# Dilated attention layer: two head pairs to a step instead of one

### Which function is being tuned?

```python
proj = jnp.matmul(h, w_in_c[j])
qkv = proj[..., :3 * DIL_WIDTH].reshape(B, S, 3, DIL_GROUPS, DIL_HEADS, HEAD_DIM)   # 3 groups, 16 heads of 64
for g, (window, dil) in enumerate(((128, 1), (512, 4), (2048, 16))):
    qg, kg = apply_rope(qkv[:, :, 0, g], ang_1d), apply_rope(qkv[:, :, 1, g], ang_1d)
    og, lg = dilated_group_attention(qg, kg, qkv[:, :, 2, g], dil, window // (2 * dil))
wts = softmax(lses)                       # over the groups
branch = sum(wts * outs)
mem_out = memory_attention(qm, mk, mv)    # 4 heads, 256 memory tokens
y = jnp.concatenate([branch, mem_out], -1) * jax.nn.silu(gate)
h = layer_norm(ALPHA * h + y @ w_out[i], ln_g[i], ln_b[i])
```

### What was edited?

A step (called a double) now takes two pairs: the transposes of both pairs of the double before, the values of both, and the scores of the next two. A double stands ahead of every second weight unit instead of a step ahead of each. Each parity of pair has a set of banks of its own, (3, 6) or (4, 5), for scores and transposes alike, and odd pairs get a second place for the turned probabilities. On ScalarE the exponentials of both pairs come first and then the scalings of both; on VectorE both pairs' maxima, then both reciprocals. In the tail the four single steps become two doubles, and the last pairs are turned and multiplied together.

```diff
+        with nc.sbuf_tensor("turned_room", [P, 2, YT * S], F32) as turned_room:
+            pass
...
-        C_STEP = {("gates", n): n for n in range(4)}
-        C_STEP.update({("qk", 2, 1 + n): 4 + n for n in range(4)})
-        C_STEP.update({("v", 1, n): 8 + n for n in range(2)})
-        C_STEP.update({("qk", 3, n): 10 + n for n in range(4)})
-        C_TAIL = 14
+        C_DOUBLE = {("gates", 0): 0, ("gates", 2): 1, ("qk", 2, 0): 2, ("qk", 2, 2): 3, ("qk", 2, 4): 4, ("v", 1, 4): 5, ("qk", 3, 2): 6}
+        C_PAIR_BANK = ((3, 6), (4, 5))
...
+        def c_turned(q, par):
+            return turned_room[:, par, 6 * S:8 * S] if q % 2 else probT[:, par, :]
+        def c_xt_bank(c, g):
+            return (4, 5) if (c, g) == (3, 2) else C_TURN_BANK
...
 # TensorE
+                    def heads_turned(i):
+                        for q in (2 * i, 2 * i + 1):
+                            pair_turned(q)
+                        for q in (2 * i, 2 * i + 1):
+                            pair_values(q)
+                    def double(i):
+                        if i:
+                            heads_turned(i - 1)
+                        for q in (2 * i, 2 * i + 1):
+                            pair_scores(q)
                     def heads(*at):
-                        if at in C_STEP:
-                            q = C_STEP[at]
-                            if q >= 2:
-                                pair_values(q - 2)
-                            pair_scores(q)
-                            if q >= 1:
-                                pair_turned(q - 1)
+                        if at in C_DOUBLE:
+                            double(C_DOUBLE[at])
...
-                    q = C_TAIL
-                    pair_values(q - 2)
-                    pair_scores(q)
-                    pair_turned(q - 1)
+                    double(7)
                     gate_half(3, 2, 0)
                     residual(L, 0)
-                    pair_values(q - 1)
-                    pair_scores(q + 1)
-                    pair_turned(q)
                     gate_half(3, 2, 1)
-                    out_unit(L, li, 0, 8, 2, (0,))
-                    pair_values(q)
-                    pair_scores(q + 2)
-                    pair_turned(q + 1)
-                    out_unit(L, li, 0, 8, 2, (1,))
-                    out_unit(L, li, 0, 0, 4, (0,))
-                    pair_values(q + 1)
-                    pair_scores(q + 3)
-                    pair_turned(q + 2)
-                    out_unit(L, li, 0, 0, 4, (1,))
+                    out_unit(L, li, 0, 8, 2)
+                    double(8)
+                    out_unit(L, li, 0, 0, 4)
                     residual(L, 1, (0,))
-                    pair_values(q + 2)
-                    pair_turned(q + 3)
                     out_unit(L, li, 1, 8, 2, (0,))
                     out_unit(L, li, 1, 0, 4, (0,))
-                    pair_values(q + 3)
+                    heads_turned(8)
                     residual(L, 1, (1,))
...
 # ScalarE
+                    def double(i):
+                        if i:
+                            for q in (2 * i - 2, 2 * i - 1):
+                                pair_turned(q)
+                        round_weights((L, "s", 2 * i + 1, 1), NEAR)
+                        for q in (2 * i, 2 * i + 1):
+                            pair_exp(q)
+                        for q in (2 * i, 2 * i + 1):
+                            pair_scaled(q)
+                        round_weights((L, "s", 2 * i + 1, 1), FAR)
...
+                        if u == 1:
+                            act.wait_ge(gate_read.sem, gate_read.at((L, "gate", 1)))
+                            nc.scalar.activation(flat2(gate[:, 0:4, :]), flat2(gate[:, 0:4, :]), ACT.Silu)
+                            nc.scalar.activation(flat2(gate[:, 8:10, :]), flat2(gate[:, 8:10, :]), ACT.Silu).then_inc(gate_ready.sem, gate_ready.next((L, "early")))
...
 # VectorE
+                    def double(i, out=None):
+                        if out:
+                            heads_out(*out, (0,))
+                        if i:
+                            pair_max(2 * i)
+                            pair_max(2 * i + 1)
+                        weights((L, "s", 2 * i + 1, 1))
+                        for q in (2 * i, 2 * i + 1):
+                            pair_recip(q)
+                        if out:
+                            heads_out(*out, (1, 2))
+                        weights((L, "s", 2 * i + 1, 1), FAR)
```

More of the change, by code:

```diff
@@ L1093, in turn @@
                                 pe.wait_ge(roped.sem, roped.at((L, c, g, b)))
-                            transposes((L, "xt", c, g, t), C_TURN_BANK[t],
+                            transposes((L, "xt", c, g, t), c_xt_bank(c, g)[t],
                                        [c_rot[:, b, m * P:(m + 1) * P] for m in (2 * t, 2 * t + 1) for b in range(NB)],
@@ L1108, in pair_scores @@
                         for par in range(2):
-                            if 4 + par in left:
-                                pe.wait_ge(*left[4 + par])
-                            left[4 + par] = (scores_read if kind == "m" else dve_read).after((L, "s", q, par))
+                            at = C_PAIR_BANK[q % 2][par]
+                            if at in left:
+                                pe.wait_ge(*left[at])
+                            left[at] = (scores_read if kind == "m" else dve_read).after((L, "s", q, par))
                         qs = slice(b * P, (b + 1) * P)
@@ L1116, in pair_scores @@
                                 if kind == "m":
-                                    m = nc.tensor.matmul(bank[4 + par][:, n * S:(n + 1) * S], c_qmT[rows, p, n * P:(n + 1) * P], mkT[rows, p, :],
+                                    m = nc.tensor.matmul(bank[C_PAIR_BANK[q % 2][par]][:, n * S:(n + 1) * S], c_qmT[rows, p, n * P:(n + 1) * P], mkT[rows, p, :],
                                                          start=True, stop=True)
@@ L1120, in pair_scores @@
                                     c0, c1, ks = ((0, S, slice(0, S)), (S, S + P, qs), (S + P, 512, qs))[n]
-                                    m = nc.tensor.matmul(bank[4 + par][:, c0:c1], cqT[rows, n, p % 4, qs], ckT[rows, n, p % 4, ks], start=True, stop=True)
+                                    m = nc.tensor.matmul(bank[C_PAIR_BANK[q % 2][par]][:, c0:c1], cqT[rows, n, p % 4, qs], ckT[rows, n, p % 4, ks], start=True, stop=True)
                                 if n == (1 if kind == "m" else 2):
@@ L1130, in pair_turned @@
                             cols = [b * S + k * P for k in range(2) for b in range(NB)] if C_PAIRS[q][0] == "m" else [k * P for k in range(4)]
-                            transposes((L, "t", q, par), C_TURN_BANK[par], [pr[:, c:c + P] for c in cols], act_read)
+                            transposes((L, "t", q, par), C_PAIR_BANK[q % 2][par], [pr[:, c:c + P] for c in cols], act_read)
                     def pair_values(q):
@@ L1150, in pair_values @@
                                     m = nc.tensor.matmul(bank[ob][64 * par:64 * par + 64, p * S:(p + 1) * S],
-                                                         mv[:, k, (2 * p + par) * DH:(2 * p + par + 1) * DH], probT[:, par, k * S:(k + 1) * S],
+                                                         mv[:, k, (2 * p + par) * DH:(2 * p + par + 1) * DH], c_turned(q, par)[:, k * S:(k + 1) * S],
                                                          start=k == 0, stop=k == 1)
@@ L1158, in pair_values @@
                                     m = nc.tensor.matmul(bank[ob][64 * par:64 * par + 64, at:at + P],
-                                                         cv[:, kb, g, h * DH:(h + 1) * DH], probT[:, par, k * P:(k + 1) * P],
+                                                         cv[:, kb, g, h * DH:(h + 1) * DH], c_turned(q, par)[:, k * P:(k + 1) * P],
                                                          start=k == 0, stop=k == 3)
                         m.then_inc(product_done.sem, product_done.next(c_out_key(L, q)))
-                    def heads(*at):
-                        if at in C_STEP:
-                            q = C_STEP[at]
-                            if q >= 2:
-                                pair_values(q - 2)
-                            pair_scores(q)
-                            if q >= 1:
-                                pair_turned(q - 1)
+                    def heads_turned(i):
[8 more added lines that the diff above has]
+                            pair_scores(q)
+                    def heads(*at):
+                        if at in C_DOUBLE:
+                            double(C_DOUBLE[at])
                     def qk_section(c):
@@ L1905, in pair_exp @@
                                 for b in range(NB):
-                                    ins = nc.scalar.activation(pr[:, b * S:(b + 1) * S], bank[4 + par][:, b * S:(b + 1) * S], ACT.Exp,
```

(51 more changed lines are left out.)

### What does the profiler show before the change?

The page is one execution under the profiler, slowest core; times in us unless marked ns, Lnnn a source line. Parts: engine busy times, 40 slices in busy tenths (PEclk is TensorE's granted clock), DMA queues, the critical chain, the costliest instruction groups (busy, mean ns, idle before and its releaser), DMA issues.

```text
span 1273.9 us, 19001 instructions
## 1 busy us (share of the span) xinstructions
PE 1241.0 (97%) x7448; PEld 1066.9 (84%) x7448; DVE 882.3 (69%) x1592; ACT 704.3 (55%) x1043; POOL 2.4 (0%) x8
## 2 busy tenths in 40 slices
PE   9999999999999999998999999999999999999997
PEld 8998888778888787877988987888888987888885
DVE  6686987784755736648567998757566998766655
ACT  5644578543467656575546576635444676644442
POOL 0000000000000000000000000000000000000000
PEclk9999999999999999999999999999999999999998
DMA  8445533546543354324354543555655543555561
GB/s 292 169 132 178 171 98 100 166 165 197 179 133 127 127 165 133 100 100 153 100 169 118 186 141 100 190 179 192 198 183 151 171 140 111 180 189 178 194 204 44
DMA packets 147118, 197.61 MB, mean 155 GB/s; under 512 B 4540, under 2 KB 102102, under 8 KB 147030
## 3 DMA queue, kind: packets, MB, share of 16 engines
q1 hardware_dynamic: 146902, 196.35, 47.8%
q0 software_dynamic: 128, 0.04, 0.0%
HBM read 195.33 MB, written 1.05 MB: 154 GB/s over the span
## 4 chain that ended last, share of the span: by engine, by line
PE 80%; DVE 11%; ACT 5%; issue 3%; DMA 0%; DVEq 0%; ACTq 0%
PE bank L519 18%; PE bank L521 17%; PE bank L520 17%; PE bank L1548 9%; PE bank L1549 5%; PE bank L607 4%; DVE w_low L2226 3%; DVE stat L2246 2%; PE bank L834 1%; ACT w_hi L1655 1%; PE bank L1121 1%; PE bank L1158 1%; PE bank L983 1%; DVE stat L2243 1%; DVE arena L2240 1%
## 5 line engine op out<-in xcount | busy, mean ns | idle before, releaser
L2226 DVE TENSOR_TENSOR w_low<-w_raw,w_hi 128x2048 fp32r<-128x2048 f32 (+5 forms) x189 | 409.0, 2182 | 92.7 <-ACT w_hi L1655 90.0
L1655 ACT ACTIVATE w_hi<-w_raw 128x2048 fp32r<-128x2048 f32 (+5 forms) x189 | 342.3, 1826 | 89.0 <-PE bank L521 67.9
L519 PE MATMUL bank<-w_hi,r_hi 128*128 128x512 f32 (+3 forms) x536 | 207.6, 387 | 1.5 <-DVE w_low L2226 1.3
L521 PE MATMUL bank<-w_hi,r_lo 128*128 128x512 f32 (+3 forms) x536 | 204.3, 381 | 0.0
L520 PE MATMUL bank<-w_low,r_hi 128*128 128x512 f32 (+3 forms) x536 | 204.0, 381 | 0.0
L1548 PE MATMUL bank<-h_both,w_hi 128*128 128x512 f32 x512 | 181.5, 398 | 0.2
L519 PE MATMUL bank<-w_hi,h_both 128*128 128x512 f32 (+3 forms) x464 | 178.0, 384 | 1.6 <-DVE h_both L2691 0.9
L521 PE MATMUL bank<-w_hi,h_both 128*128 128x512 f32 (+3 forms) x464 | 174.6, 376 | 0.0
L520 PE MATMUL bank<-w_low,h_both 128*128 128x512 f32 (+3 forms) x464 | 174.4, 376 | 0.0
L1549 PE MATMUL bank<-h_both,w_low 128*128 128x256 f32 x512 | 143.6, 280 | 0.0
L519 PE MATMUL bank<-h_both,w_hi 128*128 128x256 f32 x464 | 133.6, 288 | 1.3 <-DVE w_low L2226 1.2
(11 more groups left out here) (322 smaller groups left out, 1592.9 us busy)
## 6 DMA issues: line engine op xcount, KB each, us to landing
w_raw<-in_mlp_w SPq DMA_DIRECT2D x64, 1024.0 KB, 5.3
w_raw<-in_w_out SPq DMA_DIRECT2D x24, 1024.0 KB, 5.1
w_raw<-in_w_in_c SPq DMA_DIRECT2D x48, 512.0 KB, 4.5
w_raw<-in_w_in_c SPq DMA_DIRECT2D x18, 1024.0 KB, 5.0
w_raw<-in_w_in_a SPq DMA_DIRECT2D x12, 1024.0 KB, 7.1
w_raw<-in_w_in_b SPq DMA_DIRECT2D x12, 1024.0 KB, 5.2
w_raw<-in_w_in SPq DMA_DIRECT2D x8, 1024.0 KB, 5.2
w_raw<-in_w_out SPq DMA_DIRECT2D x8, 512.0 KB, 3.7
```

Source lines behind the costliest of these rows:

```text
L519: nc.tensor.matmul(o, lhs[0], rhs[0], start=start, stop=False)
L521: return nc.tensor.matmul(o, lhs[1], rhs[0], start=False, stop=stop)
L1655: nc.scalar.activation(w_hi[:, u % SPLIT_SLOTS, 0:kts * n], w_raw[:, u % RAW_SLOTS, 0:kts * n], ACT.Copy).then_inc(w_rounded.sem, w_rounde ...
L2226: v.tensor_tensor(w_lo(u, slice(0, m)), w_raw[:, u % RAW_SLOTS, 0:m], w_hi[:, s, 0:m].bitcast(F32), ALU.subtract)\
```

### What were the times without the change?

| | |
|---|---|
| median of 3 runs | 1275.9 us |
| the profiled execution | 1275.69 us, span 1273.9 us |
| PE busy | 1241.0 us (97%) |
| DVE busy | 882.3 us (69%) |
| ACT busy | 704.3 us (55%) |
| granted TensorE clock, mean | 0.997 |
| 350 to 580 us (steps of the dilated layer): PE, DVE, ACT busy | 225.08, 134.20, 146.27 us |
| chain that ended last | PE 80%, DVE 11%, ACT 5%, issue 3% |

### What happened to the run time?

Slower: a run takes 1.4% more time than it did.

The changed kernel takes 1293.35 us (median of 4 runs, 1292.61 to 1294.34) against 1276.01 us in the same comparison: a ratio of 1.0139, 95% interval 1.0127 to 1.0151. That is 17.3 us slower. The forecast was 1273.3 us.

A forecast was written before the change was run, and what follows sets the result against it. The prediction took TensorE to set the time in the dilated layer. Savings of 4.7 and 1.8 us less 4.1 us of new waits gave 2.4 us, 1273.5 us, put slightly lower at 1273.3 us, range 1269.5 to 1277.5.

The forecast's parts named there:

- 4.7 us of waits: Dilated layer, TensorE: waits for scaled probabilities (2.9 and 0.4 us) and the shared output bank (1.4 us) should go.
- 1.8 us of switching: Dilated layer, TensorE: eighteen steps become nine, each saving about 0.1 us on entering and as much on leaving.
- new waits for the copies out of PSUM: Values directly follow transposes, so TensorE runs into the copies: 0.46 us a double, nine times, 4.1 us lost.
- the premise that VectorE and ScalarE have slack in this layer: Dilated layer: TensorE, busy 225.08 of 230 us, sets the time; the others' order matters only where it waits.
- the comparison of about 11 us of weight units with a chain of some 7 us: Two weight units between scores and transposes outlast four tiles' exponentials and scalings, so the waits for scaled probabilities go.
- its strongest rival: ScalarE still rounding or scaling when transposes land: 1.1 us a double, 9.9 us, about 1279 us; slower by over 0.2%: 0.17.

The follow-up runs named there:

- run with mended orders: Changed kernel with the rotation waiting one unit ahead, no double rounding ahead of the copies, and all rounding before the exponentials: 1266.28 us.
- The two order edits that single steps allow: Kernel before, single steps, with the rotation waiting for one unit ahead and no rounding behind the fourth value half: 1276.59 us, ratio 0.9999.

### Why was the prediction wrong?

**What it said:** the doubles save 4.7 us of waits and 1.8 us of switching, cost 4.1 us in new waits for the copies out of PSUM, and the kernel comes to 1273.3 us, 2.6 us faster. A double is a step with two head pairs in place of one. Measured: 1293.35 us, 17.3 us slower.

**The main cause** is the order of work on ScalarE and VectorE. A unit of weights is rounded by ScalarE, then VectorE forms its low part, and only then can TensorE multiply with it. The change put ScalarE's weight rounding behind four exponentials and four scalings. VectorE's rotation waited for the low part of a unit whose rounding now came behind four copies; the four maxima waited behind the rotation, and the exponentials behind the maxima. The two engines waited for each other in turn while TensorE ran out of rounded weights. This is shown by undoing it: with the doubles on TensorE kept as they are and three edits to the other two engines' orders, the kernel took 1266.28 us, 27.1 us less than the changed kernel and 9.7 us less than before (ratio 0.9925, interval 0.9911 to 0.9940). Alone, the rotation waiting for one unit ahead instead of two gave 13.1 us, all rounding ahead of the exponentials 10.0 us, and no double rounding ahead of the copies 5.8 us. They add up to 28.9 us, so they overlap little.

**The step that failed** is the premise that VectorE and ScalarE have slack in this layer and that their order matters only where TensorE waits for them, and with it the comparison of about 11 us of weight units with a chain of some 7 us. The instructions of that chain took what was said: in the fourth double 6.2 us from the first maximum (414.19 us) to the end of the scalings (420.4). But the scores were done at about 408.2 us, so it took 12.2 us in all, and 6 us of them went before the first maximum began, behind the rotation. The probabilities were still ready in time, and TensorE's waits for them went. What came late was everything that stood behind this chain in the programs of the same two engines, the next weight rounding first. A busy share of 58% (VectorE, 350 to 580 us, before) was read as slack, though it says nothing on when an engine comes to an item. The Trainium skill, in "TensorE: Matmul & The Clock Gate", section "Architectural detail: the array is 16× 32×32, not 1× 128×128", calls ScalarE and VectorE strict FIFO; the timeline agrees, as the maxima of ready scores began 6 us late behind the rotation.

**The weights were left out of the sum.** The forecast had no term for them, because the kernel before never waited for a low part in this layer. After the change TensorE waited 8.1 us for them in four places. With all rounding ahead of the exponentials and no other edit this fell to 0.3 us, but TensorE then waited 6.0 us for the late rotation, which reads the banks that its products need, and the kernel was 10.0 us faster than the changed one.

**The new wait for copies** was set at 0.46 us for each double, 4.1 us in all. The row behind it (2.3 us, five times, in the layer ahead) counts waits of weight loads; the matmuls themselves waited 1.3 us there, once. The traces show two kinds. Where ScalarE was at hand it was small: with the orders mended the values waited 0.2 us in all, and their weight loads 1.6 us in six places. Where it was inside a rounding it was large: 3.6 us at the memory pairs, where two roundings of 3.7 us together stood ahead of the copies, and 1.3 us at 426 us, behind one rounding of 1.9 us. The forecast had named this as its strongest rival, with 1279 us for 1.1 us at every double. It came in these two places and not in nine; taking away the first of them gave 5.8 us.

**The clock** had no term either. TensorE idled 3.56 us at 471 to 475 us, and the granted clock was 0.50 in 475 to 480 us, half of full speed, 1.2 for 2.4 GHz; after a wait of 2.8 us it was 0.53 in 525 to 530 us. The same 7448 matmuls were busy for 4.7 us longer than before, and this with the 12.9 us of new waits is the 17.6 us between the two profiled spans. The clock cost more than these 4.7 us, because the doubles shorten TensorE's busy time by themselves. Against the run with mended orders, which has the same order on TensorE and no fall, the changed kernel's busy time is 9.5 us longer (1245.7 for 1236.2). The shortfall of the granted clock in 470 to 485, 525 to 535 and 575 to 585 us adds up to 8.7 us of time at full speed, a part of it while TensorE idled. So of the 27.1 us that the orders are worth, some 9 us are clock and 17.6 us idle time (45.8 for 28.2). The same page of the Trainium skill, section "What's actually happening", states these two levels and that the clock is the lower one after idling; this trace agrees, with 0.50 behind the 3.56 us of idling.

**What was right:** the doubles do remove what the forecast said, once the other engines keep up. In the run with mended orders TensorE's idle time is 28.2 us (span 1264.4 less 1236.2 busy) against 32.9 us before, 4.7 us less. That this equals the forecast's 4.7 us of old waits is in part luck: those fell from 4.7 us to none, and 0.5 us of new ones came. Its busy time is 4.8 us less, where 1.8 us had been put down for switching. One part of this can be read off. A quiet single step held up the weight products for 3.12 us (370.47 to 373.83 us less two cadences of 0.12), a double in the mended run 5.98 us (367.80 to 374.02, the same less), so a double saves 0.26 us, 2.3 us for nine. The rest may be short waits inside the transposes of single steps that count as busy: the transposes in 340 to 600 us took 29.2 us before and 26.9 us in the mended run. No run isolates it. The two order edits that single steps allow changed nothing there (ratio 0.9999, 0.9990 to 1.0008; their rounding stands ahead of the exponentials already), so it is the doubles that bring the 9.7 us.

### What carries over to other kernels?

When work is regrouped on the engine that sets the time, write down for each of the other engines the order of items between two groups, and find for each item what stands ahead of it; a chain's length is the sum along that order, with the waits on the other engine, and not the sum of its own instructions. Work that feeds the bottleneck (here the rounding of weights) goes ahead of a block that waits for the bottleneck's results, into time that the engine would idle away. A busy share of 54% or 68% is no measure of slack, and a change that came out slower may hold a gain: here 9.7 us behind a loss of 27.1 us.

### What did the runs show of the hardware?

The time lost to a stall of TensorE was more than the stall. A wait of 3.6 us was followed by a granted clock of 0.50 for 5 us and 0.90 for the next 5, some 3.5 us more at full speed with the 0.91 of the 5 us before. Taking the wait away gave 5.8 us, less than the 7 us of the two together; the waits for low parts rose by 0.9 us in that run.

The fall does not follow the length of one wait alone. In the run with all rounding ahead of the exponentials TensorE waited twice for the rotation, 2.99 us until 446.08 us and 3.04 us until 525.81 us. Behind the first the clock fell, behind the second it stayed full (granted clock behind POOL's busy time):

```profile
446.08 0.74 PE L526 MATMUL bank<-w_hi,h_both 128*128 128x512 f32 x1 [2.99 <-DVE split_t L2583]
...
445.00:450.00 5.00, 3.92 (x10) 3.11 (x11) 4.69 (x10) 0.00 (x0) 0.00 (x0) 0.66 0.00 0
525.00:530.00 5.00, 4.15 (x21) 3.30 (x22) 4.72 (x9) 0.45 (x1) 0.00 (x0) 1.00 0.00 0
```

The changed kernel has such a pair too: 0.53 after a wait of 2.8 us that ended at 526 us, and 1.00 after one of 2.85 us that ended at 445 us. What tells them apart is not shown.
